# HGRN2 heads of a two-layer hybrid backbone: whole-sequence passes replaced by half-sequence items prepared one ahead

### Which function is being tuned?

```python
def hgrn2_bidir(p_hg, lb_f, lb_b, s0_f, s0_b):
    zq, zf, zb, zi, g = (p_hg[..., j * W:(j + 1) * W] for j in range(5))
    q = heads(silu(zq)); v = heads(zi)
    def direction(z, lb, s0, flip):
        f = maximum(lb + (1.0 - lb) * sigmoid(z), HG_F_MIN)
        logf = heads(log(f)); k = heads(1.0 - f)
        ...                      # flip: all reversed in position
        return hgrn2_chunk_scan(q, k, logf, v, s0)
    return o_f + o_b, g, s_f, s_b

# one chunk of hgrn2_chunk_scan
b = cumsum(gc)                                   # over the positions of the chunk
o = (qc * exp(b)) @ S + tril(sum_k qc kc exp(b_t - b_s)) @ vc
S = exp(b_last)[..., None] * S + (kc * exp(b_last - b)).T @ vc

def hgrn2_out(o, g, gain):
    return rmsnorm(o) * gain * silu(g)           # per head
```

### What was edited?

The sequence of 2048 is cut into two halves, and a head's two directions become four items (direction, half); the context keeps one item for each direction. The body of the loop becomes four functions: `head_start` (v and q), `prep` (gate projection and decayed copies), `chunkwork` (transposes, states, D, F, O) and `head_end` (gate g, normalisation, write-out). The program lists `prep` of the next item ahead of `chunkwork` of the current one; the results of `prep`, and q and v, have two buffers, while T0, T1 and T2 stay single and get half the length. The products `kdT`, `kb` and the three of `kbi` move from VectorE to GpSimd, and the second copy into `kd_tm` moves from VectorE to ScalarE.

```diff
+        NHALF = 2 if L >= 1024 else 1
+        Lh = L // NHALF
-            T0 = B.sb(st, "T0", [128, L], F32)
+            T0 = B.sb(st, "T0", [128, Lh], F32)
...
+            kT2 = B.sb(st, "kT", [128, 2, Lh], BF16)
+            qb2 = B.sb(st, "qb", [128, 2, Lh], BF16)
...
+            def proj_win(wb, wbk, t_lo, t_hi, evac):
+                for (t0, tw) in tiles(t_hi - t_lo):
+                    bk = B.bank()
+                    for dc in range(16):
+                        B.MM(PS[:, bk, :tw], wb[:, dc, :], xn[:, dc, t_lo + t0:t_lo + t0 + tw], dc == 0, dc == 15,
+                             [wbk, f"{xnk}.{dc}"], [psk(bk)])
+                    evac(t0, tw, PS[:, bk, :tw], psk(bk))
+
+            def prep(item, par):
...
+                wb, wbk = loadj(h, 1 + dr)
+                def evf(t0, tw, ps, pk):
+                    B.ACT(T0[:, t0:t0 + tw], ps, AF.Sigmoid, [pk], ["T0"])
+                proj_win(wb, wbk, tb, tb + Lh, evf)
...
+                B.ACT(T2[:], T2[:], AF.Exp, ["T2"], ["T2"])
-                    B.TT("dve", kdT[:], kT[:], T2[:], ALU.mult, ["kT", "T2"], ["kdT"])
+                B.TT("pool", kdT, kT, T2[:], ALU.mult, [kTk, "T2"], [kdTk])
...
-                        B.TT("dve", kb[:], kT[:], T2[:], ALU.mult, ["kT", "T2"], ["kb"])
+                    B.TT("pool", kb, kT, T2[:], ALU.mult, [kTk, "T2"], [kbk])
...
                     for vi in range(3):
                         Tx, Txk = (T2, "T2") if vi % 2 == 0 else (T0, "T0")
                         B.TT("dve", v64(Tx[:]), rsel[:, :, vi:vi + 1].to_broadcast([128, NCH, 64]), v64(T1[:]), ALU.subtract, ["T1"], [Txk])
                         B.TT("dve", v64(Tx[:]), v64(Tx[:]), negm[:, dr, vi:vi + 1, :].to_broadcast([128, NCH, 64]), ALU.min, [Txk, "hgmask"], [Txk])
                         B.ACT(Tx[:], Tx[:], AF.Exp, [Txk], [Txk])
-                            B.TT("dve", kbi[:, vi, :], kT[:], Tx[:], ALU.mult, ["kT", Txk], ["kbi"])
+                        B.TT("pool", kbi2[:, par, vi, :], kT, Tx[:], ALU.mult, [kTk, Txk], [kbik])
+
+            def chunkwork(item, par):
...
+                for tt in range(TTh):
...
                     B.CP("act", kd_tm[0:64, tt, 0, :], pv[0:64, 0:128], [psk(bk)], ["kd_tm"])
-                        B.CP("dve", kd_tm[64:128, tt, 1, :], pv[64:128, 0:128], [psk(bk)], ["kd_tm"])
+                    B.CP("act", kd_tm[64:128, tt, 1, :], pv[64:128, 0:128], [psk(bk)], ["kd_tm"])
...
+            def head_end(h):
+                wb, wbk = loadj(h, 4)
+                for hf in range(NHALF):
+                    tb = hf * Lh
+                    def evg(t0, tw, ps, pk):
+                        B.ACT(sg[:, t0:t0 + tw], ps, AF.Silu, [pk], ["sgT"])
+                    proj_win(wb, wbk, tb, tb + Lh, evg)
+                    B.ACT(T0[:], oT[:, tb:tb + Lh], AF.Square, ["oT"], ["T0"])
...
+            items = []
+            for h in range(nh):
+                if NHALF == 2:
+                    items += [(h, 0, 0), (h, 0, 1), (h, 1, 1), (h, 1, 0)]
+                else:
+                    items += [(h, 0, 0), (h, 1, 0)]
+            per = len(items) // nh
+            head_start(0)
+            prep(items[0], 0)
+            for k, it in enumerate(items):
+                if k + 1 < len(items):
+                    nx = items[k + 1]
+                    if (k + 1) % per == 0:
+                        head_start(nx[0])
+                    prep(nx, (k + 1) % 2)
+                chunkwork(it, k % 2)
+                if need_out and (k + 1) % per == 0:
+                    head_end(it[0])
```

More of the change, by code:

```diff
@@ L754, in phase_hgrn @@
     def phase_hgrn(l, L, xn, xnk, wv, need_out, first):
+        NHALF = 2 if L >= 1024 else 1
+        Lh = L // NHALF
         TT_ = L // 128
-        NCH = L // 64
+        TTh = Lh // 128
+        NCH = Lh // 64
         with ExitStack() as st:
             wj = B.sb(st, "whg", [128, 2, 16, 128], BF16)
-            rst = B.sb(st, "rst", [128, L], BF16)
+            rst = B.sb(st, "rst", [128, Lh], BF16)
             mskD = B.sb(st, "hgmaskD", [128, 2, 64], BF16)
             negm = B.sb(st, "hgnegm", [128, 2, 3, 64], F32)
-            T0 = B.sb(st, "T0", [128, L], F32)
[L763 to L774, removed]
-            oT = B.sb(st, "oT", [128, L], F32)
+            T0 = B.sb(st, "T0", [128, Lh], F32)
+            T1 = B.sb(st, "T1", [128, Lh], F32)
+            T2 = B.sb(st, "T2", [128, Lh], F32)
+            qT2 = B.sb(st, "qT", [128, 2, L], BF16)
+            v_tm2 = B.sb(st, "v_tm", [128, 2, TT_, 128], BF16)
+            oT = B.sb(st, "oT", [128, L], F32)
+            sg = B.sb(st, "sgT", [128, Lh], BF16)
+            og = B.sb(st, "cathg", [128, L], BF16)
+            kT2 = B.sb(st, "kT", [128, 2, Lh], BF16)
+            qb2 = B.sb(st, "qb", [128, 2, Lh], BF16)
+            kb2 = B.sb(st, "kb", [128, 2, Lh], BF16)
+            qB2 = B.sb(st, "qB", [128, 2, Lh], BF16)
+            kdT2 = B.sb(st, "kdT", [128, 2, Lh], BF16)
+            kbi2 = B.sb(st, "kbi", [128, 2, 3, Lh], BF16)
+            qbi2 = B.sb(st, "qbi", [128, 2, NCH * 48], BF16)
+            eb2 = B.sb(st, "eb", [128, 2, NCH], F32)
+            kd_tm = B.sb(st, "kd_tm", [128, TTh, 2, 128], BF16)
             Sall = B.sb(st, "Sall", [128, NCH, 128], BF16)
@@ L778, in phase_hgrn @@
             Sch = B.sb(st, "Sch", [128, HC + 1, 128], F32)
-            eb = B.sb(st, "eb", [128, NCH], F32)
             Am = B.sb(st, "Am", [128, 2, 4, 64], BF16)
-            B.DMA("sp", rst[:], cd[f"hg_rst{L}"], (), ["rst"])
+            B.DMA("sp", rst[:], cd[f"hg_rst{L}"][:, 0:Lh], (), ["rst"])
             B.DMA("sp", mskD[:], cd["hg_maskD"], (), ["hgmask"])
@@ L787, in phase_hgrn @@
             B.MS("pool", Am[:], 0.0, ["Am0", "Am1"])
-            b64 = lambda t: t[:].rearrange("p (n c) -> p n c", c=64)
-            b16 = lambda t: t[:].rearrange("p (n c) -> p n c", c=16)
-            b416 = lambda t: t[:].rearrange("p (n i c) -> p n i c", i=4, c=16)
+            v64 = lambda ap: ap.rearrange("p (n c) -> p n c", c=64)
+            v16 = lambda ap: ap.rearrange("p (n c) -> p n c", c=16)
+            v416 = lambda ap: ap.rearrange("p (n i c) -> p n i c", i=4, c=16)
             wcnt = [0]
@@ L798, in loadj, with head_start @@
                 return wj[:, wb_], f"whg{wb_}"
-            for h in range(DBG.get('heads', NH)):
+            def proj_win(wb, wbk, t_lo, t_hi, evac):
[5 more added lines that the diff above has]
+                    evac(t0, tw, PS[:, bk, :tw], psk(bk))
+            def head_start(h):
+                hp = h % 2
                 wb, wbk = loadj(h, 3)
@@ L806, in phase_hgrn @@
                              [f"{xnk}.{dc}", wbk], [psk(bk)])
-                    B.CP("act", v_tm[:, tt, :], PS[:, bk, :128], [psk(bk)], ["v_tm"])
+                    B.CP("act", v_tm2[:, hp, tt, :], PS[:, bk, :128], [psk(bk)], [f"v_tm{hp}"])
                 if need_out:
                     wb, wbk = loadj(h, 0)
-                    def evq(m, t0, tw, ps, pk):
-                        B.ACT(qT[:, t0:t0 + tw], ps, AF.Silu, [pk], ["qT"])
-                    proj_fm(L, xn, xnk, wb, wbk, 128, evq)
@@ L814, in phase_hgrn @@
[L814 to L834, removed]
-                    B.TT("dve", kdT[:], kT[:], T2[:], ALU.mult, ["kT", "T2"], ["kdT"])
-                    for tt in range(TT_):
-                        bk = B.bank()
-                        pv = PS[:, bk, :].bitcast(BF16)
-                        B.TR(pv[:, 0:128], kdT[:, tt * 128:(tt + 1) * 128], ident_bf[:], ["kdT", "ident_bf"], [psk(bk)])
-                        B.CP("act", kd_tm[0:64, tt, 0, :], pv[0:64, 0:128], [psk(bk)], ["kd_tm"])
-                        B.CP("dve", kd_tm[64:128, tt, 1, :], pv[64:128, 0:128], [psk(bk)], ["kd_tm"])
-                    if need_out:
[L843 to L846, removed]
-                        B.TT("dve", kb[:], kT[:], T2[:], ALU.mult, ["kT", "T2"], ["kb"])
[L848 to L859, removed]
-                        for vi in range(3):
[L861 to L864, removed]
-                            B.TT("dve", kbi[:, vi, :], kT[:], Tx[:], ALU.mult, ["kT", Txk], ["kbi"])
[L866 to L879, removed]
-                        if need_out:
-                            B.CP("act", Sall[:, h0:h0 + HC, :], Sch[:, 0:HC, :], ["Sch"], ["Sall"])
-                        B.CP("pool", S32[:, sidx, :], Sch[:, HC, :], ["Sch"], ["S32"])
-                    if need_out:
-                        c0 = 16 if dr == 0 else 0
-                        for gi in range(0, NCH, 4):
-                            grp = list(range(gi, gi + 4))
-                            ab = (gi // 4) % 2
-                            bkD, bkF = B.bank(), B.bank()
-                            for q, n in enumerate(grp):
-                                pb = (n % 2) * 64
-                                ne = n - (n % 2)
-                                B.MM(PS[:, bkD, q * 64:(q + 1) * 64], kb[:, ne * 64:(ne + 2) * 64], qb[:, n * 64:(n + 1) * 64], True, True,
```

(179 more changed lines are left out.)

### What does the profiler show before the change?

How to read it: one execution, slowest core, us unless ns; L and a number is a source line. 1 busy time by engine, 2 the same in 40 slices (tenths; PEclk the granted TensorE clock), 3 DMA queues, 4 the chain that set the end, 5 groups by cost and what they waited for, 6 DMA issues and landing times.

```text
span 18165.4 us, 162673 instructions; the slowest of 8 cores (17856.5 to 18165.4 us)
## 1 busy us (share of the span) xinstructions
PE 9046.1 (50%) x58602; PEld 5195.2 (29%) x58602; DVE 4779.2 (26%) x6872; ACT 2577.4 (14%) x3750; POOL 1200.8 (7%) x1184
## 2 busy tenths in 40 slices
PE   0224783343347377767322226762333364577766
PEld 0112451121224234433211113341212123344432
DVE  0221224434432511111000011334444424211111
ACT  0222112222211000000000012112222201000000
POOL 0000010000000011000111000010000000011100
PEclk9657886565567688789555557885666575788888
DMA  9435330000023388885999944330001041699976
GB/s 173 56 37 140 96 109 9 10 11 9 11 61 132 41 113 115 113 134 169 137 151 152 139 62 127 73 104 10 11 9 13 9 124 65 89 118 117 116 163 216
DMA packets 1812571, 1608.10 MB, mean 89 GB/s; under 512 B 552309, under 2 KB 1696790, under 8 KB 1747670
## 3 DMA queue, kind: packets, MB, share of 16 engines
q0 software_dynamic: 1495392, 832.10, 36.9%
q1 hardware_dynamic: 281544, 659.68, 11.9%
q10 hardware_dynamic: 34848, 105.92, 1.5%
HBM read 2251.35 MB, written 178.26 MB: 134 GB/s over the span
## 4 chain that ended last, share of the span: by engine, by line
PE 36%; DMA 29%; DVE 19%; ACT 8%; issue 6%; POOL 2%; DVEq 1%; SPq 0%; ACTq 0%; POOLq 0%
PE PS L285 35%; DMA wd<-w_down 9%; DMA moeR<-w_up 7%; DVE T L305 4%; ACT T L296 4%; DMA wmod<-w_mod 3%; DVE Sch L308 2%; DMA whg<-w_in 2%; DMA ysm<-ys_d 2%; DVE Am L305 1%; DMA xres<-xl 1%; DVE moeR L300 1%; ACT sq L296 1%; DMA xld<-xres 1%; DVE kbi L305 1%
## 5 line engine op out<-in xcount | busy, mean ns | idle before, releaser
L285 PE MATMUL PS<-moeR 128*128 128x256 bf16 (+1 forms) x12288 | 1240.4, 266 | 1221.0 <-DMA moeR<-w_up 827.8
L285 PEld LDWEIGHTS PS<-moeR 128*128 128x128 bf16 x12288 | 1001.8, 107 | 1478.3 <-issue 1293.6
L285 PE MATMUL PS<-moeR,ysm 128*128 128x512 bf16 (+1 forms) x4352 | 984.3, 390 | 324.5 <-DVE moeR L302 235.2
L285 PE MATMUL PS<-wd,hidT 128*128 128x512 bf16 (+1 forms) x2560 | 796.5, 478 | 627.5 <-DMA wd<-w_down 609.7
L285 PE MATMUL PS<-moeR,xn_tm 128*128 128x512 bf16 x4128 | 949.5, 395 | 225.1 <-DVE moeR L300 225.1
L285 PE MATMUL PS<-XNx,whg 128*128 128x512 bf16 x4096 | 1001.6, 411 | 0.0
L285 PE MATMUL PS<-qb,kb 128*128 128x64 bf16 x1088 | 176.8, 220 | 1498.4 <-DVE Sch L308 1466.7
L296 ACT ACTIVATE T<-T 128x2048 f32<-128x2048 f32 (+3 forms) x488 | 642.5, 1317 | 1245.9 <-DVE T L305 1063.3
L305 DVE TENSOR_TENSOR hidT<-moesg,PS 128x256 bf16<-128x256 f32 (+1 forms) x384 | 131.9, 343 | 2400.0 <-PE PS L285 2381.6
L285 PEld LDWEIGHTS PS<-moeR,ysm 128*128 128x128 bf16 (+1 forms) x4352 | 439.9, 102 | 868.9 <-issue 410.9
L288 PE MATMUL PS<-ident_bf,kdT 128*128 128x128 bf16 x576 | 114.3, 276 | 1063.8 <-DVE kdT L305 953.2
(11 more groups left out here) (198 smaller groups left out, 13112.7 us busy)
## 6 DMA issues: line engine op xcount, KB each, us to landing
moeR<-w_gate POOLq DMA_DIRECT2D x192, 1024.0 KB, 17.6
moeR<-w_up POOLq DMA_DIRECT2D x192, 1024.0 KB, 23.5
wd<-w_down POOLq DMA_DIRECT2D x192, 1024.0 KB, 17.9
xld<-xres SPq DMA_DIRECT2D x128, 1024.0 KB, 5.1
ysm<-ys_d SPq DMA_DIRECT2D x128, 1024.0 KB, 7.3
wmod<-w_mod POOLq DMA_DIRECT2D x48, 2048.0 KB, 25.0
whg<-w_in POOLq DMA_DIRECT2D x144, 512.0 KB, 6.7
fntab<-fn_tab SPq DMA_DIRECT2D x16, 2048.0 KB, 8.7
```

The costliest lines, as they stand in the source:

```text
L285: self.P.op("pe", lambda e: e.matmul(out, lhsT, rhs, start=start, stop=stop), r, w)
```

### What were the times without the change?

| | |
|---|---|
| time, median of 3 runs | 18120.26 us (18089.93 to 18160.1) |
| profiled execution | 18166.93 us, span of its slowest core 18165.4 us |
| latent HGRN2 stage of layer 0, about 2690 to 5260 us of the span | PE 912.60, VectorE 1137.23, ScalarE 654.61, GpSimd 83.51 us busy of 2570 |
| latent HGRN2 stage of layer 1, about 12060 to 14695 us | PE 896.93, VectorE 1187.82, ScalarE 670.15, GpSimd 95.10 us busy of 2635 |

### Did it help?

Change in run time: +1.1%.

The changed kernel takes 18,325.73 us (median of 10 runs, 18,209.14 to 18,497.71) beside 18,120.61 us for the kernel before: ratio 1.0113, 95% interval 1.0077 to 1.0149. It is slower by 1.1%, where 18,350 us was forecast.

The account below looks back on a forecast made before the run. Latency, with no engine full, was taken to bound the latent HGRN2 stages; the terms summed to +7 to +27 us a head, +110 to +430 us for 16 heads, giving 18,350 us, range 18,090 to 18,580.

Parts of the forecast that it names:

- +12 for the steps: Per head, some 25 steps cut in halves and two more items: fixed cost about 0.16 us per half, hand-over 0.1; about +12 us.
- +5 for table loads and the split end of a head: Per head, two more ScalarE table loads and the split head_end: about +5 us.
- Double buffering hides little: Latent HGRN2 item loop: projection, prep and chunkwork stay in series, since engines run lists in order; little hidden beyond the transposes.
- 5 us a head for kb: Product kb on GpSimd: T2 is single, so kb waits in the chain; +5 us a head.
- 0 to 5 for kdT: Product kdT on GpSimd, beside one subtraction: 0 to +5 us a head.
- 0 to 15 for kbi: The kbi products leave VectorE: 0 to -15 us a head, depending on whether both engines really run at once.
- 2.45 us: GpSimd product at 1024 elements, by estimate, against VectorE's 1.22 us.
- The other side, 17,800 us: Gate projections, about 34 us a head, run under another item's vector work: 540 us go, about 17,800 us; faster 0.17.
- the +7 to +27 forecast: Sum of the cost terms for each head in us; for 16 heads +110 to +430 us.
- Its chances: Chances given for the whole kernel's time: faster 0.17, same 0.20, slower 0.63.

### Why was the prediction right?

**The main cause is the cutting.** With the halves alone, the items in plain order and the products left on VectorE, the two latent HGRN2 stages took 5505.6 us instead of 5192.7: +312.9 us, 19.6 for each of 16 heads. (The length of a stage runs from its first loads to its last store of a head.) Most of it sits in prep, a chain of some 25 dependent steps that alternate between engines: kT to the first state step took 76.5 us for a whole forward direction and twice 42.3 for two halves, while the rest of an item, from the first state step to the next kT, halved (58.4 us and twice 29.2). That is 8.0 us a direction, 16 of the 19.6 us of a head; where the other 3.5 lie was not traced. Of the 8.0 us, 1.28 is a second table load before the logarithm. Some 6.5 us are left for the steps, about 0.26 for each of 25 by estimate: a ScalarE exponential took 1.92 us whole and twice 1.06 in halves, a VectorE subtraction 2.30 and twice 1.24, so 0.18 to 0.20 us more, and an extra step adds a hand-over to the next engine of about 0.1 us. The prediction had +12 for the steps and +5 for table loads and the split end of a head, 17 us in all: the right terms, a little small.

**"Double buffering hides little" was right.** The prediction said that projection, prep and chunk work would stay in series whatever the buffers. With the items in plain order, prep and then its own chunk work, the two latent stages took 5427.8 us, and with prep listed one item ahead 5437.9. The reason is the one argued: each engine takes its list in order, so VectorE and ScalarE finish prep of the next item before they begin the chunk work of this one, and TensorE reaches the next projection only behind chunk work that waited for VectorE. Two buffers permit an overlap; the listing has to make it. The Trainium skill (PSUM — Partial Sum Buffer, section Engine vs sequencer instructions) states that the queues of ScalarE, VectorE and GpSimd are strictly first in, first out; the traces agree, most plainly where a weight load stood behind GpSimd's products: moving only its place in the list took the two stages from 6077.1 to 5074.7 us.

**Moving products to GpSimd was no loss, nor much of a gain.** The prediction added 5 us a head for kb, 0 to 5 for kdT and took off 0 to 15 for kbi. Measured: -4.9 us a head with halves, -4.1 with whole sequences (5127.1 us for both stages), the moved copy included. The product was over-estimated at 2.45 us; it takes 2.13 for 128 x 1024. The full 15 for kbi needed both engines to run at once, and beside the VectorE steps of prep they do not: a product grew from 2.13 to 3.17 us beside a VectorE step, and a VectorE step from 1.23 to 2.97 beside a product. The Trainium skill (SBUF — State Buffer, section SBUF: two separate sides) says that GpSimd and a VectorE operation with two SBUF inputs take a shared port as an exclusive lock for a whole instruction; the trace agrees, the ends of the operations follow one another.

**The other side, 17,800 us, was a real path that the change did not take.** With the gate projection listed two items ahead and its weights loaded before prep, the projection left the chain and the stages fell to 5074.7 us, 363 us under the change, 22.7 for a head, and 118 us under the kernel before. The prediction priced this path at 34 us a head, 540 in all, which was too much. Two of a head's four items gained 8.5 and 8.1 us from one kT to the next, about the 8.6 us of a projection; the two beside the border of heads, where TensorE has v, q and g to project besides, gained 4.3 us together. What holds them there was not tested.

**The sum**: +19.6 - 4.9 + 0.6 = +15.3 us a head, inside the +7 to +27 forecast; 16 heads are +245 us in the latent stages, where the median time rose by 205 us. The difference lies in the context stages, which the prediction left out. Their items are not cut, so they pay nothing for halves: from the kernel before to the change they went from 680 to 657 us in layer 0 and from 394 to 380 in layer 1, 37 us in all (medians of the eight cores in the profiled executions; to the last store of a head in layer 0, to the first load of the next phase in layer 1). Which part of the change shortens them was not separated. That the forecast of 18,350 us came within 25 us of the measured 18,325.73 is in part luck, since the terms that it had too small and the one that it left out pull opposite ways. Its chances need care as well: if less than 2% counts as the same, the forecast itself, 1.3% up, and the measured 1.1% are both the same, to which it gave 0.20.

### What carries over to other kernels?

Before double-buffering an item loop, write down for each engine the order in which it will meet the pieces: if the producer of item k+1 is listed whole, in front of the consumer of item k, on every engine, nothing overlaps, and the piece to move ahead is the one that the idle engine could do, with the load that feeds it and the queue that issues this load. Cutting a chain of short dependent steps in two has a price, fixed time times steps, that only a real overlap pays back. Taking work from an engine that is a link in a chain helps only by the time it leaves that chain.

### What did the runs show of the hardware that was not expected?

- GpSimd and VectorE, both with two operands in SBUF, ran one after the other: 3.17 us for a product of 2.13, and 2.97 us for a VectorE step of 1.23; at 2048 elements 6.06 us for a step of 2.29.
- A weight load issued from GpSimd's queue behind its products cost more than the projection that it fed: with the projection moved ahead and its load left behind prep, the two latent stages took 6077.1 us, and with the load moved too, 5074.7 us, 15.7 us less for each of 64 items, where the projection takes 8.6 in the changed kernel.
- An idle time is not the cost of what ended it: TensorE was idle for 42.84 us before the late projection, but also for 44.71 us beside prep in the changed kernel, where no load was late.
